# One decoder layer on eight Trainium2 cores: a table and a first product carried across stage borders, row turns moved among the ConvFFN units

## The chip, the cores and the metric

The kernel runs on the 8 cores of one Trainium2 chip. Each core has a TensorE (PE) for matrix products, a VectorE (DVE), a ScalarE (ACT) and a GpSimd (POOL) for elementwise work, a SyncE (SP) that issues transfers, and 16 DMA engines. The cores share nothing here: each works on its own rows with the same weights. The metric is the device time of the slowest core in microseconds (us), as the median of several runs.

## The reference, cut to what matters

Per core there are 17 tiles of 128 rows: 2048 rows of one prompt and 16 samples of 8 rows. One layer computes:

```
h  = rms_norm(x) * (1 + scale_m) + shift_m
z  = h @ w_in                        # -> s5_u | gm_u | gm_v | g_a | g_b
y5, h_last = s5_scan(s5_u, state)    # 32 groups of 16 channels, 64 complex states each
y_a = glu(gelu(y5));  y_b = (u * mix(v)) @ w_gm_out
x  = x + gate_m * ((sig(g_a)*y_a + sig(g_b)*y_b) @ w_out)
h2 = rms_norm(x) * (1 + scale_f) + shift_f
up = h2 @ w_up                       # 5632 columns
conv = b + full[t]*w0 + full[t+1]*w1 + full[t+2]*w2   # full = past rows, then up
x  = x + gate_f * ((gelu(conv_gate) * conv_val) @ w_down)
y  = rms_norm(x);  new conv state = the last two rows of full
```

The S5 scan is done in chunks of 8 rows. The state that each chunk adds (S) is a product on TensorE; S is then turned by tables of cosines and sines of the chunk's angle (256 chunks, 16 pairs of groups), scanned with a real decay, turned back, and multiplied out by TensorE.

## The kernel before, in words

There are five stages, one after the other. Each is a block of five instruction streams, one per engine, whose order is written out by hand with semaphores, and each ends with all engines meeting.

**Front** (`stage_front`). DVE computes the powers of the S5 decay with many small operations, then `wp_group` and `lc_group`, each in four quarters (four products of 128x512 and four sums of 64x512), which build the matrices LA, KC and LC. PE turns the input tiles by blocks of four (`turn`, released by `diag`, which needs `modulation`, which needs the four `mod` products), and projects them (`proj`). `evict` writes hT, odd columns by DVE with a quarter between two of them, even ones by ACT. DVE's `table_angle` and ACT's `table` make four tables of angles; SP stores each to a scratch tensor in HBM (L178) and waits for the last (L179, L180). POOL loads weights and computes the rows of gates (L204 to L212).

**S5** (`stage_s5`). SP loads the tables back in eight pieces of two pairs (L819, two slots). Per piece n, PE computes S (`la`, L908), DVE multiplies it by the table (L1084, L1085), frees S, combines into M, scans into G, multiplies back and writes HS (L1110, L1111). P, Q, M and G are one buffer each, so that a piece begins only when the HS of the one before is written. POOL's first load of gate weights waits for the first table piece. PE's `y` turns HS into outputs, which ACT takes through a gelu.

**Mix** (`stage_mix`) holds the gMLP and the merge of the branches. It is not touched.

**Out** (`stage_out`). Per tile PE computes two products of 512 columns (L1648) and turns the row of two tiles before (L1657). DVE adds the residual and norms (L1690 to L1712), ACT takes the squares and copies the turned rows to hT (L1675). POOL loads the first two pairs of up weights (`load_wu`).

**ConvFFN** (`stage_ffn`). PE walks a list of units. An up unit is 16 products of 512 columns for one chunk of 128 columns of `up` ("g" for the gate half, "v" for the value half, L1892), or 16 of 136 columns for the samples ("s", L1885). Part 0 is 1024 rows, then 8 down units of 44 products (L1904), then part 1 with the samples, then six tail units that turn the state rows (L1912), then 9 down units. A unit u takes PSUM slot u % 4 and waits until unit u - 4 is done, which DVE tells by `s_free`. After each up unit ACT applies tap 2 (L1929), DVE taps 1 and 0 (L1999 to L2008; for the samples L2018 to L2029), ACT the gelu (L1945), and POOL multiplies gate by value (L1795, L1799). The tail rows go through two halves of the buffer `yt`, each free again when its transfer has landed (L2075, SP's L1859 and L1860). The first down unit after them waits for PSUM and for all products of POOL (`s_at` 66). POOL begins the stage with five operations on the past rows (L1814 to L1820), for which ACT's first tap waits.

The units before:

```
units = (UP_A + UP_B0 + [("down", t) for t in range(8)] + UP_B + [("tail", b) for b in range(6)] +
         [("down", t) for t in range(8, 17)])
...
if b == 0:
    e.wait_ge(s_free, at[("up", 1, 21, "s")] + 1)
```

## Time and profile before

| what | value |
|---|---|
| time, median of 3 runs (each) | 1161.84 us (1161.52, 1161.84, 1317.27) |
| the profiled execution's own time | 1164.58 us |
| its span, slowest core (core 1) | 1163.0 us |
| spans of the 8 cores | 1146.6 to 1163.0 us |
| busy on core 1: PE, DVE, ACT, POOL | 1048.0, 764.0, 498.0, 301.5 us |
| mean granted TensorE clock, by core | 0.939 to 0.952 |

The profile is one execution, told on its slowest core. A granted clock of 1.00 is TensorE's level of 2.4 GHz and 0.50 its level of 1.2 GHz. The stages of core 1 begin at about 0, 167, 274, 569 and 649 us.

### The profile page before, as it was taken

To read this page: it belongs to the slowest core of one execution; us is meant where nothing else is said; L and a number is where in the kernel's file an instruction comes from. 1 tells how busy PE (TensorE), PEld (TensorE's weight loads), DVE (VectorE), ACT (ScalarE), POOL (GpSimd) and SP (SyncE) were. 2 spreads that over 40 slices of the span, in tenths; PEclk is the share of its full clock that TensorE was granted. 3 is DMA by queue.
4 is the path that set the end of the run, shared out by engine and by line. 5 is a ranking of instruction groups with operands and counts; after the bars stand their busy time and mean duration, and the time that the engine had idled before them with its cause. 6 is when DMAs were issued, how large, how long until landed. Compare 5 with 4: busy or idle time off the path is not lost. (4 is left out here: it accounts for less than half of the span.)

```text
span 1163.0 us, 18966 instructions; the slowest of 8 cores (1146.6 to 1163.0 us)
## 1 busy us (share of the span) xinstructions
PE 1048.0 (90%) x6544; PEld 558.9 (48%) x6544; DVE 764.0 (66%) x1228; ACT 498.0 (43%) x729; POOL 301.5 (26%) x271
## 2 busy tenths in 40 slices
PE   2499936888999989999999799999999999997996
PEld 2486623445655535444444344444444554554443
DVE  6767759994556635555599577777324999996322
ACT  2635532554344435544355444455113555551111
POOL 4011102214100111210000355554224445441322
PEclk9889965678999989999999799999999999998998
DMA  9876257937200244572399399995124455520232
GB/s 151 197 151 149 39 187 146 188 75 83 61 2 2 32 42 69 76 138 65 138 244 253 110 130 131 131 132 74 73 103 128 61 72 73 74 37 27 91 109 91
DMA packets 133803, 120.23 MB, mean 103 GB/s; under 512 B 35620, under 2 KB 117316, under 8 KB 133676
## 3 DMA queue, kind: packets, MB, share of 16 engines
q0 software_dynamic: 102576, 52.47, 35.6%
q1 hardware_dynamic: 31132, 66.53, 17.5%
q8 instruction: 54, 0.88, 0.3%
q14 instruction: 41, 0.34, 0.1%
HBM read 147.28 MB, written 23.61 MB: 147 GB/s over the span
## 5 line engine op out<-in xcount | busy, mean ns | idle before, releaser
L1892 PE MATMUL pp<-hT,gy_region 128*128 128x512 bf16 (+1 forms) x1408 | 310.4, 381 | 1.6 <-PEq L1611 1.6
L1892 PEld LDWEIGHTS pp<-hT,gy_region 128*128 128x128 bf16 x1408 | 136.6, 98 | 166.3 <-issue 5.6
L1904 PE MATMUL pp<-wdn,aT 128*128 128x512 bf16 x748 | 163.5, 382 | 2.3 <-DVEq L2078 2.3
L1795 POOL TENSOR_TENSOR aT<-Cg,Cv 128x1024 bf16<-128x1024 f32 (+1 forms) x44 | 103.4, 2350 | 121.8 <-DVE Cv L2002 65.8
L1904 PEld LDWEIGHTS pp<-wdn,aT 128*128 128x128 bf16 x748 | 73.5, 98 | 91.6 <-issue 4.8
L1956 ACT ACTIVATE junk<-x1t 128x1024 bf16<-128x1024 f32 x17 | 18.0, 1057 | 148.0 <-POOL x1t L1807 148.0
L1929 ACT ACTIVATE Cv<-pp,bcv,wc 128x1024 f32<-128x1024 f32 (+1 forms) x44 | 53.0, 1205 | 64.8 <-PE pp L1892 64.8
L1807 POOL TENSOR_TENSOR x1t<-x1t,yt 128x512 f32<-128x512 f32 x34 | 43.0, 1265 | 133.1 <-DVE yt L2045 133.0
L1929 ACT ACTIVATE Cg<-pp,bcv,wc 128x1024 f32<-128x1024 f32 (+1 forms) x44 | 53.0, 1205 | 52.6 <-PE pp L1892 52.6
L1549 DVE SCALAR_TENSOR_TENSOR tB<-tB,tZ 128x512 f32<-128x512 f32 (+1 forms) x40 | 24.4, 611 | 77.8 <-ACT tZ L1435 77.5
L1367 PE MATMUL pp<-hT,wga 128*128 128x512 bf16 (+1 forms) x320 | 67.0, 353 | 3.8 <-DMA wyb<-w_gm_out 3.8
L1382 PE MATMUL pp<-hT,wgb 128*128 128x512 bf16 (+1 forms) x320 | 65.4, 347 | 0.0
L2045 DVE TENSOR_TENSOR yt<-pp,gf_bc 128x512 f32<-128x512 f32 x34 | 23.4, 688 | 57.2 <-PE pp L1904 54.2
L1648 PE MATMUL pp<-wo_gated,mergedT 128*128 128x512 bf16 x256 | 57.5, 379 | 1.6 <-PEq L1250 1.6
L1186 POOL DMA_DIRECT2D gy_region<-w_up x22 | 20.5, 933 | 127.0 <-DVE xtB L1690 92.1
L908 PE MATMUL pp<-uT,LA 32*128 32x272 bf16 x256 | 26.9, 389 | 25.1 <-DVE fin_s L1089 13.3
L1945 ACT ACTIVATE Cg<-Cg 128x1024 f32<-128x1024 f32 (+1 forms) x44 | 46.2, 1051 | 7.0 <-DVE Cg L2008 6.2
L1367 PEld LDWEIGHTS pp<-hT,wga 128*128 128x128 bf16 x320 | 29.1, 99 | 35.0 <-issue 5.6
L1999 DVE SCALAR_TENSOR_TENSOR Cg<-pp,wc,Cg 128x1023 f32<-128x1023 f32 x22 | 28.2, 1283 | 26.3 <-ACT Cg L1929 26.3
L1431 ACT ACTIVATE tA<-pp 128x512 f32<-128x512 f32 (+1 forms) x40 | 21.4, 534 | 55.5 <-PE pp L1367 55.5
L1382 PEld LDWEIGHTS pp<-hT,wgb 128*128 128x128 bf16 x320 | 29.0, 98 | 30.2
L2050 DVE RECIPROCAL rs_all<-rs_all 128x1 f32<-128x1 f32 x17 | 2.8, 164 | 57.2 <-ACT rs_all L1958 57.2
(335 smaller groups left out, 1899.5 us busy)
## 6 DMA issues: line engine op xcount, KB each, us to landing
gy_region<-w_up POOLq DMA_DIRECT2D x44, 512.0 KB, 7.6
xt<-x SPq DMA_DIRECT2D x17, 512.0 KB, 11.1
...
```

The costliest lines, as they stand in the source:

```text
L908: ins = e.matmul(pb[2 * ri + par][:, 0:NCH], LA[rows, q, s_, ri, :], uT[rows, q, s_, :], start=(s_ == 0), stop=(s_ == 7), tile_position=(3 ...
L1367: ins = e.matmul(pb[0][:, 0:tn], wga[r][:, k, :], hT[:, k, t0:t0 + tn], start=(k == 0), stop=(k == 7))
L1382: ins = e.matmul(pb[1][:, 0:tn], wgb[r][:, k, :], hT[:, k, t0:t0 + tn], start=(k == 0), stop=(k == 7))
L1549: e.scalar_tensor_tensor(bb[:, 0:tn], bb[:, 0:tn], 1.0, z[:, 0:tn], ALU.add, ALU.mult).then_inc(s_br, 1)
L1648: ins = e.matmul(pb[2 * (t % 2) + h], mergedT[:, k, t * 128:(t + 1) * 128], w[:, k, h * 512:(h + 1) * 512], start=(k == 0), stop=(k == 7))
L1795: e.tensor_tensor(aT[:, i, 0:m], Cg[n % 2][:, 0:m], Cv[n % 2][:, 0:m], ALU.mult).then_inc(s_at, 1)
L1807: e.tensor_tensor(x1t[m % 2][:, sl], x1t[m % 2][:, sl], yt[:, sl], ALU.add).then_inc(s_yr, 1)
L1892: ins = e.matmul(ps[:, c0:c0 + n_], W[:, k, half, :], h2T[:, k, t0 + c0:t0 + c0 + n_], start=(k == 0), stop=(k == 7))
L1904: ins = e.matmul(ps[:, h * 512:(h + 1) * 512], aT[:, kc, loc:loc + 128], wdn[:, kc, h * 512:(h + 1) * 512], start=(kc == 0), stop=(kc == 21))
L1929: e.activation(C[:, 0:m], pp[at[un] % 4][:, halo:halo + m], AF.Identity, bias=bcv[:, c:c + 1], scale=wc[:, c, 2:3]).then_inc(s_tap, 1)
L1945: e.activation(Cg[n % 2][:, 0:m], Cg[n % 2][:, 0:m], AF.Gelu_apprx_tanh).then_inc(s_ge, 1)
L1999: e.scalar_tensor_tensor(C[:, 1:NA], ps[:, 0:NA - 1], wc[:, c, 1:2], C[:, 1:NA], ALU.mult, ALU.add).then_inc(s_t1, 1)
```

## The change

It has six parts.

1. The first of the four tables stays in a buffer K.E0 that both stages see. SP neither stores nor loads it; table pieces 2 to 7 go through the two halves of the same buffer. DVE's pieces 0 and 1, and POOL's first load of gate weights, no longer wait for a load.
2. The first `la` moves from the start of the S5 stage to the end of PE's stream in the front.
3. `lc_group(3)`, late on DVE, becomes `lc_last` on POOL: four products of 128x512 and four differences of 64x512, placed behind the first load of gate weights. `lc_group(0)` takes the place of `wp_group(2)` ahead of `modulation`, and `wp_group(2)` goes in quarters between the evictions of block 0 (`wp_group` is split into `wp_quarter`, with the same operations).
4. In the S5 stage the four pair buffers swap roles from piece to piece, and the wait for HS and the final states moves from the end of a piece to behind the first three operations of the next.
5. The past row operations move to the start of POOL's stream in the out stage. The first two up units of the ConvFFN run on PE in the out stage's last two steps, one ahead of each of the last two turns; the PSUM slot becomes (u + 3) % 4.
6. Four of the six tail units move into part 1 of the ConvFFN, behind chunks 11, 13, 17 and 19, with DVE's two copies each (`tail_rows`) behind that chunk's sample convolution. Two tail units stay at the end.

The diff, cut (left out are the splitting of `wp_group`, declarations of semaphores, the removed text of what moves, and further places where `% 4` becomes `(... + 3) % 4`):

```diff
@@ -101,7 +101,7 @@
-        E = [mk("E%d" % i, [128, 1024]) for i in range(2)]
+        E = [K.E0[:, i, :] for i in range(2)]
@@ -172,12 +173,12 @@
-                for qq in range(4):
+                for qq in range(1, 4):
...
-                e.wait_ge(s_to[0], 64)
-                e.wait_ge(s_to[1], 64)
+                e.wait_ge(s_to[0], 48)
+                e.wait_ge(s_to[1], 48)
@@ -194,6 +195,22 @@
+
+                def lc_last():
+                    lv = [hT[:, 2 * i:2 * i + 2, 1536:2048].bitcast(F32).rearrange("p s (a b) -> p s a b", a=16) for i in range(4)]
+                    e.wait_ge(s_lcz, 1)
+                    e.wait_ge(s_CT, 10)
+                    e.wait_ge(s_wc, 4)
+                    e.wait_ge(s_ap, 1)
+                    for i, (A_, C_) in enumerate(((APr, CTr), (APi, CTi), (APr, nCTi), (APi, CTr))):
+                        e.tensor_tensor(lv[i], p2(A_, 7), w2(C_[:]), ALU.mult).then_inc(s_lc, 1)
+                    for ri in range(2):
+                        for gi in range(2):
+                            sl = slice(gi * 64, (gi + 1) * 64)
+                            e.wait_ge(s_lc, 4)
+                            if ri or gi:
+                                e.wait_ge(s_lcd, 2 * ri + gi)
+                            e.tensor_tensor(K.LC[sl, 6:8, ri, :, gi * 16:(gi + 1) * 16], lv[2 * ri][sl], lv[2 * ri + 1][sl], ALU.subtract).then_inc(s_lcd, 1)
@@ -204,7 +221,10 @@
                         e.wait_ge(s_rrow, j)
+                    if j == 0:
+                        lc_last()
                     e.dma_start(out=rbad[:], in_=K.bada.rearrange("(o n) -> o n", o=1)[:, cs].to_broadcast([17, 512])).then_inc(s_rb, 16)
+                    e.wait_ge(s_lcd, 4)
                     e.wait_ge(s_rev, j + 1)
@@ -353,6 +373,15 @@
+                e.wait_ge(s_ua, 17)
+                e.wait_ge(s_la, 8)
+                e.wait_ge(s_kc, 12)
+                for ri in range(2):
+                    for s_ in range(8):
+                        for i in range(2):
+                            rows = slice(32 * i, 32 * i + 32)
+                            e.matmul(pb[2 * ri + i][:, 0:NCH], K.LA[rows, 0, s_, ri, :], uT[rows, 0, s_, :],
+                                     start=(s_ == 0), stop=(s_ == 7), tile_position=(32 * i, 0))
@@ -404,6 +433,8 @@
+                    if b == 3:
+                        e.wait_ge(s_lcd, 4)
                     for k in range(0, 8, 2):
...
@@ -568,7 +607,7 @@
-                        e.wait_ge(s_wp, 3 if jg < 2 else 4)
+                        e.wait_ge(s_wp, 2 + jg)
@@ -704,8 +746,8 @@
                 ts(ph2[:, 1, :], ph2[:, 0, :], 16.0, None, ALU.mult)
+                lc_group(0)
                 kc(1)
-                wp_group(2)
                 modulation()
@@ -730,7 +772,7 @@
                     diag(t)
-                evict(0, lc_quarter, 0)
+                evict(0, wp_quarter, 2)
                 kc(2)
@@ -754,7 +796,6 @@
                 table_angle(2)
-                lc_group(3)
                 table_angle(3)
@@ -786,8 +827,8 @@
-        E = [mk("E_%d" % i, [128, 2, 512]) for i in range(2)]
-        P, Q, M, G = (mk("%s_pair" % nm, [128, 2, 512]) for nm in "PQMG")
+        E = [K.E0[:, :, i * 512:(i + 1) * 512] for i in range(2)]
+        PQMG = [mk("pair%d" % i, [128, 2, 512]) for i in range(4)]
@@ -816,12 +857,10 @@
                 def tables(n):
-                    e.dma_start(out=E[n % 2][:], in_=K.scr_tab[:, :, 2 * n:2 * n + 2, :].rearrange("p r a c -> p r (a c)")).then_inc(s_tab[n % 2], 16)
+                    e.dma_start(out=E[n % 2], in_=K.scr_tab[:, :, 2 * n:2 * n + 2, :].rearrange("p r a c -> p r (a c)")).then_inc(s_tab[n % 2], 16)
...
                     e.dma_start(out=pst, in_=K.scv[:, b * 1408:(b + 1) * 1408]).then_inc(s_past, 16)
-                tables(0)
-                tables(1)
                 e.dma_start(out=g2r, in_=K.g2.rearrange("(o n) -> o n", o=1).to_broadcast([17, D])).then_inc(s_g2, 16)
@@ -878,7 +917,6 @@
                     e.dma_start(out=K.modrow[:, c0:c0 + 512], in_=m).then_inc(s_mo[i % 2], 16)
-                e.wait_ge(s_tab[0], 16)
                 load(4)
@@ -898,8 +936,7 @@
-                    if n:
-                        e.wait_ge(s_Sfree, n)
+                    e.wait_ge(s_Sfree, n)
@@ -969,7 +1006,6 @@
-                la(0)
@@ -1077,10 +1113,11 @@
-                    e.wait_ge(s_tab[n % 2], 16 * (n // 2 + 1))
-                    e.wait_ge(s_sps, n + 1)
+                    P, Q, M, G = PQMG if n % 2 == 0 else PQMG[2:] + PQMG[:2]
+                    if n >= 2:
+                        e.wait_ge(s_tab[n % 2], 16 * (n // 2))
...
-                        e.wait_ge(s_v, n_v)
+                        e.wait_ge(s_sps, n)
@@ -1088,6 +1125,9 @@
                     e.wait_ge(s_v, pq)
+                    if n:
+                        e.wait_ge(s_HS, 2 * n)
+                        e.wait_ge(s_fp, 2 * n)
                     m0 = done(e.tensor_tensor(M[:, 0, :], P[:, 0, :], Q[:, 1, :], ALU.add))
@@ -1111,9 +1151,6 @@
-                    if n < 7:
-                        e.wait_ge(s_HS, 2 * n + 2)
-                        e.wait_ge(s_fp, 2 * n + 2)
@@ -1630,7 +1669,17 @@
-
+                tmp = yg[:, 0:704].rearrange("p (c n) -> p c n", n=16)
+                p0, p1 = K.pastT[:, :, 1:17, 0], K.pastT[:, :, 1:17, 1]
+                w0 = K.wc[:, :, 0:1].to_broadcast([128, 44, 16])
+                w1 = K.wc[:, :, 1:2].to_broadcast([128, 44, 16])
+                e.memset(K.pastT[:, :, 0, :], 0.0).then_inc(K.s_fpast, 1)
+                e.tensor_tensor(tmp, p0, w0, ALU.mult).then_inc(K.s_fpast, 1)
+                e.wait_ge(K.s_fpast, 2)
+                e.tensor_tensor(p0, p1, w1, ALU.mult).then_inc(K.s_fpast, 1)
+                e.wait_ge(K.s_fpast, 3)
+                e.tensor_tensor(p0, p0, tmp, ALU.add).then_inc(K.s_fpast, 1)
+                e.tensor_tensor(p1, p1, w0, ALU.mult).then_inc(K.s_fpast, 1)
@@ -1649,6 +1698,17 @@
                     t = step - 2
+                    if step > NT - 1:
+                        half = step - NT
+                        if half == 0:
+                            e.wait_ge(s_ev, 8)
+                            e.wait_ge(K.s_wu[0], 32)
+                        else:
+                            e.wait_ge(s_gx, 2)
+                        for c0 in (0, 512):
+                            for k in range(8):
+                                ins = e.matmul(pp[3 - 3 * half][:, c0:c0 + 512], K.wu[0][:, k, half, 0:128], hT[:, k, c0:c0 + 512], start=(k == 0), stop=(k == 7))
+                        ins.then_inc(K.s_fps, 1)
                     if t >= 0:
@@ -1689,6 +1749,7 @@
                             else:
+                                e.wait_ge(K.s_fpast, 5)
                                 e.tensor_tensor(yg[:, sl], pb[2 * (t % 2) + h], K.gm_s[:, sl], ALU.mult).then_inc(s_gx, 1)
@@ -1762,8 +1823,11 @@
-        UP_B = [("up", 1, i, w) for i in range(1, 22) for w in "gvs"]
-        units = (UP_A + UP_B0 + [("down", t) for t in range(8)] + UP_B + [("tail", b) for b in range(6)] +
+        TAIL_AFTER = {11: 0, 13: 3, 17: 1, 19: 4}
+        TAILS = [0, 3, 1, 4, 2, 5]
+        TAIL_NEEDS = {0: 7, 3: 9, 1: 15, 4: 17, 2: 21, 5: 21}
+        UP_B = [un for i in range(1, 22) for un in [("up", 1, i, w) for w in "gvs"] + ([("tail", TAIL_AFTER[i])] if i in TAIL_AFTER else [])]
+        units = (UP_A + UP_B0 + [("down", t) for t in range(8)] + UP_B + [("tail", b) for b in TAILS[4:]] +
...
@@ -1854,10 +1907,11 @@
-                for b in range(11):
-                    e.wait_ge(s_co, b + 1)
-                    e.dma_start(out=K.pcv[:, b * 512:(b + 1) * 512], in_=so[b % 2][0:2]).then_inc(s_cout[b % 2], 16)
-                    e.dma_start(out=K.scvo[:, b * 512:(b + 1) * 512], in_=so[b % 2][2:34]).then_inc(s_cout[b % 2], 16)
+                for n in range(11):
+                    e.wait_ge(s_co, n + 1)
+                    c0 = (2 * TAILS[n // 2] + n % 2) * 512
+                    e.dma_start(out=K.pcv[:, c0:c0 + 512], in_=so[n % 2][0:2]).then_inc(s_cout[n % 2], 16)
+                    e.dma_start(out=K.scvo[:, c0:c0 + 512], in_=so[n % 2][2:34]).then_inc(s_cout[n % 2], 16)
@@ -1870,7 +1924,9 @@
-                    ps = pp[u % 4]
+                    if u < 2:
+                        continue
+                    ps = pp[(u + 3) % 4]
@@ -1906,8 +1962,7 @@
                         b = un[1]
-                        if b == 0:
-                            e.wait_ge(s_free, at[("up", 1, 21, "s")] + 1)
+                        e.wait_ge(s_free, at[("up", 1, TAIL_NEEDS[b], "s")] + 1)
                         for c in range(8 * b, min(8 * b + 8, 44)):
@@ -1926,7 +1981,7 @@
-                    e.activation(C[:, 0:m], pp[at[un] % 4][:, halo:halo + m], AF.Identity, bias=bcv[:, c:c + 1], scale=wc[:, c, 2:3]).then_inc(s_tap, 1)
+                    e.activation(C[:, 0:m], pp[(at[un] + 3) % 4][:, halo:halo + m], AF.Identity, bias=bcv[:, c:c + 1], scale=wc[:, c, 2:3]).then_inc(s_tap, 1)
...
@@ -2051,6 +2106,23 @@
+                def tail_rows(b):
+                    j = TAILS.index(b)
+                    u = at[("tail", b)]
+                    e.wait_ge(s_tp, j + 1)
+                    for h in range(2):
+                        n = 2 * j + h
+                        if n == 11:
+                            continue
+                        if n < 2:
+                            e.wait_ge(s_yr, 16)
+                        else:
+                            e.wait_ge(s_cout[n % 2], 32 * (n // 2))
+                        ins = e.tensor_copy(so[n % 2], pp[(u + 3) % 4][0:34, h * 512:(h + 1) * 512])
+                        ins.then_inc(s_co, 1)
+                    e.wait_ge(s_co, min(2 * j + 2, 11))
+                    e.nop().then_inc(s_free, 1)
+
@@ -2061,21 +2133,10 @@
-                for b in range(6):
-                    u = at[("tail", b)]
-                    e.wait_ge(s_tp, b + 1)
-                    for h in range(2):
-                        s = 2 * b + h
-                        if s == 11:
-                            continue
-                        if s < 2:
-                            e.wait_ge(s_yr, 16)
-                        else:
-                            e.wait_ge(s_cout[s % 2], 32 * (s // 2))
-                        ins = e.tensor_copy(so[s % 2], pp[u % 4][0:34, h * 512:(h + 1) * 512])
-                        ins.then_inc(s_co, 1)
-                    e.wait_ge(s_co, min(2 * b + 2, 11))
-                    e.nop().then_inc(s_free, 1)
+                    if i in TAIL_AFTER:
+                        tail_rows(TAIL_AFTER[i])
+                for b in TAILS[4:]:
+                    tail_rows(b)
```

## Rows read from the trace of the kernel before

**Rows 1.** The page: the chain that ended last, shares of the span by line.

```profile
PE pp L1892 23%; PE pp L1904 14%; PE pp L1885 1%; DVE Cv L2005 1%; DVE Cg L2005 1%; DVE Cg L2008 0%; DVE Cv L2008 0%; DMA s_conv<-yt 0%; DVE yt L2075 0%; DVE Sg L2018 0%; DVE Sg L2022 0%; DVE Sv L2022 0%; PE pp L1912 0%; DVE Sg L2029 0%; POOLq L1775 0%
```

**Rows 2.** Timeline, front's end: start, length, what; in brackets idle before, releaser.

```profile
150.79 0.69 DVE L578 TENSOR_TENSOR wvt<-APr,CTr 128x512 f32<-128x512 f32 x1
...
156.41 2.55 DVE L473 TENSOR_TENSOR xt<-F 128x1024 f32<-128x1024 f32 x2
...
155.43 2.19 ACT L403 ACTIVATE xt<-xt,nhalf 128x1024 f32<-128x1024 f32 x2
160.19 2.29 ACT L403 ACTIVATE xt<-xt,nhalf 128x1024 f32<-128x1024 f32 x2 [2.57 <-DVE xt L603]
```

**Rows 3.** Timeline of the S5 stage's start, core 1, then core 4.

```profile
166.98 3.81 PE L908 MATMUL pp<-uT,LA 32*128 32x272 bf16 x32 [11.81 <-PEq L46]
...
174.27 1.22 DVE L1084 TENSOR_TENSOR P_pair<-pp,E 128x1024 f32<-128x1024 f32 x1 [7.14 <-DMA E<-scr_tab]
...
179.24 1.23 DVE L1084 TENSOR_TENSOR P_pair<-pp,E 128x1024 f32<-128x1024 f32 x1 [8.25 <-DMA E<-scr_tab]
```

**Rows 4.** Timeline of the front before the first turn, DVE, then PE.

```profile
50.99 0.69 DVE L559 TENSOR_TENSOR KC<-pp,bm 128x512 bf16<-128x512 f32 x1 [5.71 <-PE pp L250]
...
56.93 0.44 DVE L524 TENSOR_TENSOR modT<-pp,bg 128x272 f32<-128x272 f32 x1
...
51.86 0.95 PE L233 MATMUL pp<-cT,wad 128*128 128x17 bf16 x32 [0.18 <-DMA wad<-w_ada]
58.40 10.36 PE L290 MATMUL pp<-dg,xt 128*128 128x128 f32 x64 [5.59 <-DVE dg L635]
```

**Rows 5.** Timeline of the front, a POOL operation beside two of DVE.

```profile
97.79 1.26 POOL L210 TENSOR_TENSOR mod_row<-mod_row,bada_row 17x512 f32<-17x512 f32 x1 [15.65 <-ACT mod_row L433]
...
97.33 0.29 DVE L635 TENSOR_SCALAR dg<-ident,rs_all 128x128 f32<-128x128 f32 x1 [0.46 <-DVE rs_all L631]
97.53 0.16 DVE L631 RECIPROCAL rs_all<-rs_all 128x1 f32<-128x1 f32 x1
97.79 1.34 DVE L635 TENSOR_SCALAR dg<-ident,rs_all 128x128 f32<-128x128 f32 x1
```

**Rows 6.** Timeline inside the S5 stage, DVE and PE.

```profile
184.83 1.22 DVE L1084 TENSOR_TENSOR P_pair<-pp,E 128x1024 f32<-128x1024 f32 x1 [0.31 <-DVE fin_p L1113]
...
242.76 0.65 PE L960 MATMUL pp<-HS,LC 128*32 128x272 bf16 x8 [0.93 <-DVE HS L1111]
```

**Rows 7.** Timeline, PE, from the out stage's first products to the ConvFFN's.

```profile
569.30 10.52 PE L1648 MATMUL pp<-wo_gated,mergedT 128*128 128x512 bf16 x48 [1.61 <-PEq L1250]
...
643.64 1.01 PE L1657 MATMUL pp<-identb,hrB 128*128 128x128 bf16 x8 [5.12 <-DVE hrB L1712]
646.64 1.01 PE L1657 MATMUL pp<-identb,hrB 128*128 128x128 bf16 x8 [1.99 <-DVE hrB L1712]
649.21 31.07 PE L1892 MATMUL pp<-hT,gy_region 128*128 128x512 bf16 x130 [1.56 <-PEq L1611]
```

**Rows 8.** Table by stretch: span, us; busy PE, PEld, DVE, ACT, POOL; clock; DMA.

```profile
650.00:652.00 2.00, 2.00 (x6) 0.76 (x5) 0.00 (x0) 0.00 (x0) 1.85 (x2) 0.50 0.83 277
```

**Rows 9.** Loads of up weights: one in the timeline, then landing times of L1187.

```profile
666.60 0.95 POOL L1186 DMA_DIRECT2D gy_region<-w_up  x1 [0.42 <-issue]
...
DMA to landing us min/median/max: 7.6/7.8/26.6
```

**Rows 10.** ConvFFN part 1: PE in the chain, DVE's timeline, then what follows.

```profile
903.72 6.91 PE pp L1892 x32
910.63 0.95 PE pp L1885 x16
...
1003.77 1.27 DVE L2005 SCALAR_TENSOR_TENSOR Cg<-pp,wc,Cg 128x1018 f32<-128x1018 f32 x1
...
1011.55 1.27 DVE L2005 SCALAR_TENSOR_TENSOR Cg<-pp,wc,Cg 128x1018 f32<-128x1018 f32 x1
...
1059.51 1.28 DVE L2075 COPY yt<-pp 34x512 f32<-34x512 f32 x2 [0.76 <-PE pp L1912]
...
1057.61 6.20 PE L1912 MATMUL pp<-ident,tail 128*34 128x128 f32 x40 [4.62 <-DVE tail L2026]
...
1066.86 5.52 PE L1904 MATMUL pp<-wdn,aT 128*128 128x512 bf16 x17 [2.26 <-DVEq L2078]
...
1059.30 0.47 POOL L1799 TENSOR_TENSOR aT<-Sg,Sv 128x134 bf16<-128x134 f32 x1 [0.71 <-ACT Sg L1949]
```

75 lines of the change are left out of this document (39 added, 36 removed).

## The prediction, made before the result was known

> **What bounds the kernel.** I read the busy shares first, then the slices, then the chain. PE is busy 1048.0 of 1163.0 us. The chain [rows 1] ends in the ConvFFN, PE nearly all of it: its products must run, so a change can only gain where PE stands still or its granted clock is at half. The timeline shows four such places that the change touches: 5.6 us before the first turn [rows 4], 11.8 us at the border of front and S5 with DVE idle for 7.1 us more [rows 3], the border of out stage and ConvFFN [rows 7], and the tail units [rows 10]. The mix stage, 274 to 569 us, stays as it is. Numbers are core 1's, the slowest.
>
> **The sum's base.** The profiled execution took 1164.58 us (span 1163.0 and 1.6 around it), 2.74 above the median of 1161.84. Terms are taken off 1164.58, and the 2.74 at the end.
>
> **Front's beginning.** DVE idles 5.71 us ahead of kc(1) [rows 4]. lc_group(0), a group like the one at 150.79 to 156.4 [rows 2], takes 5.6 and fills that hole, so modulation no longer stands behind wp_group(2) and starts when the last `mod` product is done, 52.8 instead of 56.93 [rows 4]: 4.1 us earlier. But the eight POOL operations of lc_last begin behind their weight load, near 54.3. A POOL operation on 512 elements took 1.26, and a DVE operation begun with it took 1.34 instead of 0.29: it ended with POOL's, plus its own time [rows 5]. So from 54.3 to about 66 (eight by 1.26 and DVE's turns between) each such DVE operation waits up to 1.1. Three of the four dg operations fall in: the fourth ends near 58.7, 1.0 before the old one. Then the quarters of wp_group(2), eight operations, collide with the last four of POOL, about 4 by 0.9, against a gain at the start of turn(0) of 1.0 to 1.5 and some 2 us in which DVE used to wait for PE. Net: 0.2 gained. Bounds: 4.1 if nothing is blocked, -3.5 if all the 10.1 us of POOL stop DVE (4.1 less 10.1, with 2.5 hidden). POOL's own queue: the row load behind lc_last goes out near 66 and is wanted at 78, so it is covered; had it not been, row(1) would move with it.
>
> **Front's end.** lc_group(3) lies between table_angle(2) and (3): 5.6 us of DVE go [rows 2]. Next late is ACT: it ended the third pair of sines at 155.43 + 2.19 = 157.6, and could then start the last at once, not at 160.19. 2.6 gained, minus a little as four table stores now follow closely: 2.5 (2.0 to 2.7). PE's first `la` (3.81 at half clock [rows 3]) begins when the last u is written near 155.5 and ends near 159.3, under those sines and stores. If that cover were gone it would cost 3.8.
>
> **Start of S5.** DVE's first product began at 174.27, 7.3 after the stage's start, 7.14 of it waiting for the first table piece [rows 3]. Now it needs neither load nor product: it begins 0.3 behind the border. 7.0 gained (6.5 to 8.1; core 4 waited 8.25 [rows 3]). POOL's load of gate weights moves along with DVE, and so does the load of table piece 2, so their distance to use stays.
>
> **Pair buffers.** Ahead of each of seven pieces DVE waited 0.31 for its own last results [rows 6]. The wait now stands behind three operations and costs nothing: 7 by 0.31 = 2.2. But near piece 5 PE had only 0.93 of wait for HS left [rows 6]; beyond that PE and its clock are late. I take 1.5 (0.9 to 2.2).
>
> **Out stage and first unit.** Two units of 16 products at the full rate, 10.52/48 = 0.219 per product [rows 7], are 3.5 each, less their overlap 3.46. The first fits into the 5.12 us before the turn of tile 15, the second begins behind that turn and delays the last turn by about 0.9; with that turn at 0.6 instead of 1.01 [rows 7] the stage ends 0.25 later. The ConvFFN has two units less: 6.9. And the clock: after 5.12 idle the two turns took 1.01 and the first ConvFFN products ran at 0.50 [rows 8]; 130 products took 31.07 [rows 7] where 130 by 0.216 are 28.1, a loss of 3.0. With PE busy in the gap the longest idle is about 1.6, and after 1.61 of idle the 48 products at 569.30 ran at the full rate [rows 7]. I count 2.4 of the 3.0. Sum 6.9 + 2.4 - 0.25 = 9.1 (6.6 to 9.6). What hides the rest: POOL's five past row operations, ahead of ACT's first tap before, run at 569 to 576 where POOL is idle and DVE mostly reads PSUM. Nothing in SP's queue moves. POOL's third load of up weights (issue 666.60 [rows 9]) waits for the second pair of units and for POOL's first product; both come about 6.5 earlier, it goes out near 660, its second half lands 7.8 later [rows 9] near 669, and PE wants it at 670.2. Covered by one us only.
>
> **Tails.** DVE's length per chunk of part 1 is 7.78, PE's 6.91 + 0.95 = 7.86 [rows 10]: DVE is as full as PE. Each moved tail puts two copies, 1.28 and about 0.15 of semaphores, on DVE, and eight transposes on PE, 0.95 at the full clock (estimated from 6.20 for 40, partly at half). DVE is later: 4 by 1.43 less 10 by 0.08 of slack = 5.0 to 5.7, I take 5.3. At the end, before, PE went from the last conversion of the samples (1057.4) to the first down product at 1066.86: 9.5. Now it has twelve transposes, 1.74 + 0.85 + 0.15 = 2.75, about as long as POOL's last product, 1059.77 [rows 10]. 6.7 gained, 5.3 paid: 1.4 (-1.5 to 3). A tail unit also takes a PSUM slot, so PE may stall up to half a us per tail; DVE is later anyway, so that costs nothing more. The tail rows' stores were never further than 3 us from their copies and are now 14 us apart.
>
> **Added waits.** evict(3) on ACT and DVE waits for lc_last, done 60 us before. The first up unit on PE waits for the first up weights, issued behind tile 6, ten tiles before; even at 26.6 [rows 9] they are there. DVE's tile 16 waits for the past rows, done 60 us before. Behind each stands the rest of its stage, so that a late one would count in full; none is near. The tail unit's wait is for a chunk four before its own.
>
> **Sum.** 0.2 + 2.5 + 7.0 + 1.5 + 9.1 + 1.4 = 21.7. 1164.58 - 21.7 = 1142.9, less 2.74: 1140.1. I say 1140, 1.9% faster. A measurement of this kernel tells about 2%, 23.2 us, from no change: 1138.6 is the border.
>
> **The Trainium skill on POOL and DVE.** After the row of 1.34 above comes a rule: "SBUF — State Buffer", section "Who interferes with whom", has it that a GpSimd operation and a DVE operation with two SBUF inputs take one pair of ports as a lock for the whole instruction. The dg row agrees with a block to the end. By that rule all sixteen operations would be strictly one after the other, which is the lower bound above, and the time would be that of rival 2.
>
> **Rivals.**
> 1. *POOL's group costs DVE little, and the parts come in at their upper ends.* Front's beginning 2.5, pair buffers 2.2, tails 2.5 in place of 0.2, 1.5 and 1.4: 4.1 more, 1136. For it: DVE waits for PE between evictions in turn(0). Against: the 1.34 row.
> 2. *POOL's group blocks DVE on the front's path.* Front's beginning -3.5 in place of 0.2, and 1.2 more because turn(0), begun and stopped, stays longer at half clock: 1145. For it: the same row. Against: DVE has idle time in turn(0).
> 3. *The tail units cost more than they return, and DVE stays the bound.* If each moved tail costs 2.2 of DVE (a wait for a store or for PE between the copies), 8.8 less 0.8 is 8.0 against 6.7: -1.3 for 1.4, 1143. For it: DVE is full. Against: nothing is near its due time.
> 4. *Slower: up weights come late.* The load wanted at 670.2 has one us of slack. If loads in this stretch landed in 26.6, as one of six did [rows 9], the first would be there at 661 + 26.6 = 687.6: PE stands 17.4 and loses 2.4 of clock. Each next pair is issued when its slot is free and wanted four units, 13.8, later: 0.9 + 26.6 - 13.8 = 13.7 of standing each. The gain is gone with the second late pair (33.5 against 21.7), and three make 47: 1187. It decides from a landing of 9 us for the first. Against: those 26.6 lay among the out stage's tile loads, and the median is 7.8.
> 5. *The change doesn't do what it says*: the table stays, but the border waits for a store anyway. It does, in both; that is in the term for the front's end.
>
> **Chances.** Forecast with its bounds 0.50, rival 1 0.23, rival 2 0.14, rival 3 0.10, rival 4 0.03. Some 0.15 of the forecast's and all of rival 1 lie below 1138.6: faster 0.38. Slower 0.03, within 2% 0.59. The range takes in rivals 1 to 3: 1134 to 1147.
>
> **What would show it.** Right: the S5 stage begins 2.5 to 3 earlier and DVE's first product 0.3 behind it; no idle 0.31 ahead of L1084's successor; two groups of 16 L1892-like products between the last turns, and the first ConvFFN products at clock 1.00; DVE without idle from chunk 11 on and its samples' last copy 5 us later relative to chunk 11; 2.8 us from there to the down product. The front's part shows in the start and end of turn(0), and in dg and wvt operations of 1.0 and more while POOL runs. Wrong: turn(0) ending over 3 us later, PE idle ahead of the fifth ConvFFN chunk's products, or half clock in part 1.

## The result and the profile after

The changed kernel was faster than the kernel before by 1.1%: ratio 0.9886, 95% interval 0.9858 to 0.9915. It rests on three executions of the changed kernel (1146.98, 1148.06 and 1150.36 us) and five of the kernel before (1159.16 to 1162.58); where cores of an execution ran at a lower clock than the rest (three of the changed kernel's six, hence their median of 1163.26, one of the kernel before's six, and cores 4 to 7 in k1 to k4 below), their time is not compared. A second measurement on another chip gave 0.9877 (0.9832 to 0.9922), median 1149.13. Forecast were 1140 us and a range of 1134 to 1147: the direction was right, and the size came out 8 to 9 us short, outside the range.

The profiled execution took 1150.36 us. The spans of its cores, before against after:

| core | 0 | 1 | 2 | 3 | 4 | 5 | 6 | 7 | mean |
|---|---|---|---|---|---|---|---|---|---|
| before | 1152.6 | 1163.0 | 1146.6 | 1149.9 | 1160.5 | 1149.0 | 1150.8 | 1161.5 | 1154.2 |
| after | 1138.3 | 1145.2 | 1148.8 | 1145.9 | 1140.3 | 1134.4 | 1134.8 | 1139.3 | 1140.9 |

I read ten points that both kernels have from the timeline of PE or DVE, and took means over the cores. The last eight cut the span into the stretches of the table; the first two are used further down. They are: the start of the first product of `dg` and `xt` (first turn), the first product of the samples' turn behind it (its end), the last product of the front's projections, DVE's first product of an S5 piece, the first mix product (`wGM`), the first product of the out stage, the first ConvFFN product behind the last turn of `hrB`, the first down product, the last conversion of the samples' rows, and the first down product behind it.

| stretch | before | after | gained, mean | gained, core 1 | forecast |
|---|---|---|---|---|---|
| start to the end of the projections | 155.0 | 159.2 | -4.2 | -6.1 | 0.2 |
| from there to DVE's first S5 product | 17.3 | 9.4 | 7.9 | 9.8 | 2.5 + 7.0 |
| S5 | 99.4 | 98.0 | 1.4 | 1.5 | 1.5 |
| mix (not touched) | 289.7 | 291.1 | -1.4 | 2.6 | 0 |
| out stage | 79.9 | 80.3 | -0.4 | -0.4 | -0.25 |
| ConvFFN part 0 | 161.9 | 154.0 | 7.9 | 8.7 | 9.3 |
| down to the last conversion of the samples | 245.4 | 250.8 | -5.4 | -5.4 | -5.3 |
| from there to the down product | 9.9 | 2.9 | 7.0 | 6.7 | 6.7 |
| rest | 95.7 | 95.2 | 0.5 | 0.4 | 0 |

The first row stands out. There DVE makes four products `dg`, each a scaled identity, with which PE scales and turns the first tiles ("first turn"). The front's beginning in the timeline of core 1, DVE, then POOL, then PE (these answer to [rows 4] and [rows 5]):

```profile
54.32 0.44 DVE L555 TENSOR_TENSOR modT<-pp,bg 128x272 f32<-128x272 f32 x1
...
55.35 4.41 DVE L674 TENSOR_SCALAR dg<-ident,rs_all 128x128 f32<-128x128 f32 x1
...
59.94 1.22 DVE L674 TENSOR_SCALAR dg<-ident,rs_all 128x128 f32<-128x128 f32 x1
...
55.58 1.07 POOL L206 TENSOR_TENSOR hT<-APr,CTr 128x512 f32<-128x512 f32 x1
...
58.62 1.05 POOL L206 TENSOR_TENSOR hT<-APi,CTr 128x512 f32<-128x512 f32 x1
59.81 5.48 POOL L213 TENSOR_TENSOR LC<-hT 64x512 bf16<-64x512 f32 x4
...
53.13 1.01 PE L253 MATMUL pp<-cT,wad 128*128 128x17 bf16 x32 [4.57 <-DMA wad<-w_ada]
59.91 0.77 PE L310 MATMUL pp<-dg,xt 128*128 128x128 f32 x2 [5.77 <-DVE dg L674]
61.30 0.77 PE L310 MATMUL pp<-dg,xt 128*128 128x128 f32 x2 [0.63 <-DVE dg L674]
...
64.11 9.32 PE L310 MATMUL pp<-dg,xt 128*128 128x128 f32 x58 [0.64 <-DVE dg L674]
```

Modulation is early, as intended: `modT` at 54.32 and not at 56.93 [rows 4]. Then the first `dg` takes 4.41 us where a free one takes 0.29 [rows 5]. It ends at 59.76, when the last of POOL's four products is done (58.62 + 1.05 = 59.67). The next three take 1.22 each, beside POOL's four differences (1.37 each). PE starts the first turn at 59.91 and stops for each `dg`. On seven of the eight cores the first `dg` took 4.40 to 4.48. On the eighth, core 2, it took 1.14, but the operation ahead of it, the second of modulation, took 4.74 instead of 0.30. That row begins 0.48 us ahead of GpSimd's first product (54.88 and 55.36), while GpSimd issues a load; what starts the hold is not shown.

The S5 border, PE, DVE and ACT of core 1 (against [rows 2, 3]):

```profile
161.26 3.38 PE L383 MATMUL pp<-uT,LA 32*128 32x272 bf16 x32
...
170.60 1.23 DVE L1121 TENSOR_TENSOR pair<-pp,E 128x1024 f32<-128x1024 f32 x1
...
157.79 2.19 ACT L432 ACTIVATE xt<-xt,nhalf 128x1024 f32<-128x1024 f32 x2
...
161.59 4.26 ACT L432 ACTIVATE xt<-xt,nhalf 128x1024 f32<-128x1024 f32 x4
```

The 7.14 that DVE waited for a table piece are gone, and PE's first S5 products lie under ACT's last sines.

The out stage's end and the first ConvFFN products, PE, core 1, then core 2 (against [rows 7]):

```profile
630.57 3.62 PE L1710 MATMUL pp<-hT,gy_region 128*128 128x512 bf16 x16
635.85 0.61 PE L1717 MATMUL pp<-identb,hrB 128*128 128x128 bf16 x8 [1.67 <-DVE hrB L1773]
636.30 3.62 PE L1710 MATMUL pp<-hT,gy_region 128*128 128x512 bf16 x16
639.75 0.61 PE L1717 MATMUL pp<-identb,hrB 128*128 128x128 bf16 x8
641.77 18.51 PE L1948 MATMUL pp<-hT,gy_region 128*128 128x512 bf16 x85 [1.41 <-PEq L1650]
663.58 56.71 PE L1948 MATMUL pp<-hT,gy_region 128*128 128x512 bf16 x262 [0.93 <-DMA gy_region<-w_up]
...
665.68 54.51 PE L1948 MATMUL pp<-hT,gy_region 128*128 128x512 bf16 x244 [2.91 <-DMA gy_region<-w_up]
```

The two units stand between the turns, the longest idle is 1.67, the turns take 0.61 and not 1.01, and 85 products take 18.51, 0.218 each: the full rate from the first one. But PE stands for the third up weights, 0.93 us here and 2.91 on core 2; five cores show such a stall, 0.24 to 2.91. Part 0 took 152.9 on the three cores without one.

Part 1's end, DVE, then POOL, then PE, core 1 (against [rows 10]):

```profile
1029.63 1.26 DVE L2084 TENSOR_TENSOR Sg<-Sg,pastT 128x34 f32<-128x34 f32 x1
...
1032.46 1.28 DVE L2060 SCALAR_TENSOR_TENSOR Cg<-pp,wc,Cg 128x1018 f32<-128x1018 f32 x1 [0.27 <-DVE yt L2121]
...
1040.25 1.27 DVE L2060 SCALAR_TENSOR_TENSOR Cg<-pp,wc,Cg 128x1018 f32<-128x1018 f32 x1
...
1028.50 2.34 POOL L1859 TENSOR_TENSOR aT<-Cg,Cv 128x1018 bf16<-128x1018 f32 x1 [4.25 <-DVE Cv L2063]
...
1040.81 1.11 PE L1941 MATMUL pp<-hT,gy_region 128*128 128x136 bf16 x16
1046.97 2.72 PE L1967 MATMUL pp<-ident,tail 128*34 128x128 f32 x12 [5.05 <-DVE tail L2081]
1049.48 25.68 PE L1960 MATMUL pp<-wdn,aT 128*128 128x512 bf16 x111
```

A chunk of DVE is still 7.79 long (1040.25 - 1032.46), with tail copies between chunks; at the end 12 transposes of 2.72 stand where 40 of 6.20 stood, and the down products follow at once.

### The profile page after: what moved, and what is told of

It reads as the page before. It is cut to its first block and busy times, and to the rows that moved or that the text cites. A ratio compares the mean times of both kernels' runs of the same rounds, so it can differ in the third digit from the quotient of the medians.

```text
span 1148.8 us, 18974 instructions; the slowest of 8 cores (1134.4 to 1148.8 us)
## 1 busy us (share of the span) xinstructions
PE 1038.7 (90%) x6544; PEld 552.0 (48%) x6544; DVE 764.1 (67%) x1220; ACT 495.9 (43%) x729; POOL 311.2 (27%) x279
## 5 line engine op out<-in xcount | busy, mean ns | idle before, releaser
L1948 PE MATMUL pp<-hT,gy_region 128*128 128x512 bf16 (+1 forms) x1376 | 302.5, 380 | 5.4 <-DMA gy_region<-w_up 2.9
L1948 PEld LDWEIGHTS pp<-hT,gy_region 128*128 128x128 bf16 x1376 | 132.9, 97 | 166.4 <-issue 8.9
L310 PE MATMUL pp<-dg,xt 128*128 128x128 f32 x256 | 33.4, 292 | 9.1 <-DVE dg L674 9.1
L1223 POOL DMA_DIRECT2D gy_region<-w_up x22 | 20.6, 936 | 71.2 <-DVE xtB L1750 37.1
```

Of the source, the lines that this page charges most:

```text
L310: ins = e.matmul(pb[g % 3][:, tt * 128:(tt + 1) * 128], xt[t % NX][:, k * 128:(k + 1) * 128], dg[t % 4][:], start=True, stop=True)
L1948: ins = e.matmul(ps[:, c0:c0 + n_], W[:, k, half, :], h2T[:, k, t0 + c0:t0 + c0 + n_], start=(k == 0), stop=(k == 7))
```

## Experiments

In the recorded expectations turn(0) is the first turn, part B the up units of part 1, and D8 the first down product behind them. Two theories of the front's loss: **A**, GpSimd's group holds VectorE's operations; **B**, the modulation's transfers or TensorE's clock. The means of the eight cores for all kernels that touch it:

| kernel | first turn | its end | projections end | DVE's first S5 product |
|---|---|---|---|---|
| before | 57.8 | 67.6 | 155.0 | 172.3 |
| changed | 59.6 | 72.9 | 159.2 | 168.6 |
| changed, second chip | 59.8 | 72.8 | 159.5 | 169.1 |
| k1, group on VectorE | 55.6 | 65.0 | 152.5 | 164.1 |
| k2, after four `dg` | 55.0 | 65.5 | 153.0 | 162.5 |
| k2 again, third chip | 54.7 | 65.1 | 152.7 | 162.2 |
| k3, after four evictions | 55.3 | 64.4 | 156.7 | 166.4 |
| k4, products spaced | 56.4 | 69.0 | 155.8 | 165.3 |
| k12, behind row 1's loads | 55.0 | 64.9 | 158.6 | 168.4 |

k1 to k4 ran on one chip, and their whole times are means of its cores 0 to 3 over all executions (before: 1153.0). The changed kernel did not run on that chip, so what the expectations say of whole times against it can't be judged there. On cores 0 to 3 of the second chip the changed kernel was 11.3 under the kernel before.

**k1: the group back on VectorE.**

```
-                    if j == 0:
-                        lc_last()
...
                 table_angle(2)
+                lc_group(3)
                 table_angle(3)
```

> The changed kernel, with the last C-power group alone put back to VectorE, where it stood before the change (between the third and the fourth table angle); everything else of the change stays. Theory A (GpSimd's four products, queued one behind the other, hold VectorE's first diagonal product for 4.4 us, and its four differences slow the other three): turn(0) starts at about 55 us instead of 59.6 (mean of the eight cores), the last projection of the front ends some 8 us earlier than in the changed kernel (about 151 to 152), and the last table sines 2.7 us later than there beside that end; the whole comes out 4 to 5 us faster than the changed kernel (about 1145 against 1149). Rival B (turn(0) and the rows behind it are late because of the modulation's transfers or TensorE's clock): the last projection still ends within 1 us of 159 and the whole is 2 to 3 us slower than the changed kernel, since the group stands in front of the last table again.

Theory A holds: the first turn starts 4.0 us earlier than in the changed kernel and the projections end 6.7 earlier (8 were expected). B fell here. The border to S5 is 11.6 and not 9.4: the group in front of the last table costs 2.2. Cores 0 to 3: 1138.8, 14.2 under the kernel before. So the reordering without GpSimd's group is worth 2.5 at the end of the projections (155.0 to 152.5), and the group takes 6.7.

**k2: the group after the four diagonal products.**

```
                     e.wait_ge(s_ap, 1)
+                    e.wait_ge(s_dg, 4)
                     for i, (A_, C_) in enumerate(...):
```

> The changed kernel; GpSimd starts the last C-power group only after VectorE's first four diagonal products. Theory A: the first diagonal product takes 1.2 us and not 4.4, turn(0) starts at 54 to 56 us; the group now lies beside VectorE's quarters and evictions of the first samples, which lose 2 to 5 us; sum 2 to 6 us faster than the changed kernel at the end of the projections. Rival B: turn(0) keeps its start within 1 us of 59.6 and nothing moves. Rival C (the collision costs VectorE the same wherever it falls): turn(0) is early, but the last projection ends within 1 us of 159.

Timeline of its first chip, core 1: DVE, POOL, PE.

```profile
53.33 0.29 DVE L675 TENSOR_SCALAR dg<-ident,rs_all 128x128 f32<-128x128 f32 x1
...
57.75 0.81 DVE L685 TENSOR_SCALAR hT<-pp,modT 128x512 bf16<-128x512 f32 x1 [2.73 <-PE pp L311]
58.47 1.35 DVE L574 TENSOR_TENSOR wvt<-APr,pastT 128x512 f32<-128x512 f32 x1
59.74 1.75 DVE L574 TENSOR_TENSOR wvt<-APi,pastT 128x512 f32<-128x512 f32 x1
...
55.17 1.06 POOL L207 TENSOR_TENSOR hT<-APr,CTr 128x512 f32<-128x512 f32 x1 [1.63 <-DVE dg L675]
...
53.76 7.67 PE L311 MATMUL pp<-dg,xt 128*128 128x128 f32 x48 [1.64 <-DVE dg L675]
```

`dg` takes 0.29, where 1.2 was expected. Three of the four products now run beside DVE's wait of 2.73 for PE and its first eviction. The quarters still pay (1.35 and 1.75 for 0.68), the evictions from PSUM, 0.80 to 0.81, do not. The projections end 6.2 earlier than in the changed kernel: just above what was expected, and rival C is out for this place. Cores 0 to 3: 1135.2, 17.8 under before.

**k3: the group after the first four evictions.** (`e.wait_ge(s_evd, 4)` in that line's place.)

> The changed kernel; GpSimd starts the last C-power group only when VectorE has evicted its four halves of the first four samples (after turn(0), beside the second K matrices and the second set of diagonal products). Theory A: turn(0) starts at 54 to 56 us and ends near 67.6 as in the kernel before; what the collision takes from VectorE there lies beside TensorE's modulation rows, so the projections end 4 to 7 us ahead of the changed kernel and the whole is 3 to 6 us faster. Rival C (the same cost wherever it falls): turn(1) is late by 4 us in the place of turn(0) and the projections end within 1 us of 159.

The first turn started at 55.3, as expected, and ended at 64.4, earlier than expected; the projections gained 2.5, less than the 4 to 7. Two waits of TensorE between the turn's end and there grew against k2, in the mean of the cores: that for weights from 1.6 to 4.0, and that for the next block's `dg`, again beside the group, from nothing to 1.6. PE of core 1, then POOL:

```profile
74.58 1.89 PE L354 MATMUL pp<-wad,cT 128*17 128x512 bf16 x8 [2.92 <-DMA wad<-w_ada]
...
97.47 3.57 PE L354 MATMUL pp<-wad,cT 128*17 128x512 bf16 x8 [6.12 <-DMA wad<-w_ada]
...
76.89 0.59 POOL L227 DMA_DIRECT2D bada_row<-b_ada  x1
79.13 1.26 POOL L231 TENSOR_TENSOR mod_row<-mod_row,bada_row 17x512 f32<-17x512 f32 x1 [1.65 <-DMA bada_row<-b_ada]
...
81.48 0.93 POOL L222 DMA_DIRECT2D wad<-w_ada  x1
```

The bias row stands behind the group in GpSimd's queue and went out at 76.89; the row waited for it, and the next weights left at 81.48, where in the second run of k2 they left at 77.92 on the same core. Cores 0 to 3: 1138.7.

**k4: a wait between the four products.**

```
                     for i, (A_, C_) in enumerate(...):
+                        if i:
+                            e.wait_ge(s_lc, i)
```

> The changed kernel; GpSimd waits on a semaphore between the four products, each for the one before, so that VectorE's waiting product can come in between two of them; same work at the same place. Theory A with the lock kept over operations that follow without a gap: the first diagonal product takes 1.2 to 1.5 us in the place of 4.4, turn(0) starts 2.5 to 3.5 us earlier (56 to 57 us), the whole 1 to 3 us faster. If the pair is released after each operation anyway and something else holds the product, nothing moves (turn(0) within 0.5 us of 59.6).

DVE and POOL of core 1:

```profile
55.58 1.45 DVE L676 TENSOR_SCALAR dg<-ident,rs_all 128x128 f32<-128x128 f32 x1
...
57.21 1.01 DVE L676 TENSOR_SCALAR dg<-ident,rs_all 128x128 f32<-128x128 f32 x1
...
55.86 1.08 POOL L208 TENSOR_TENSOR hT<-APr,CTr 128x512 f32<-128x512 f32 x1
57.08 1.06 POOL L208 TENSOR_TENSOR hT<-APi,CTi 128x512 f32<-128x512 f32 x1
```

The same work at the same place, but 1.2 apart and not 1.02: the first `dg` takes 1.45 and not 4.41, and the turn starts 3.2 earlier. So VectorE was not held by one operation for 4.4 us, but by four that followed without a gap. The projections still end 3.3 later than without the group (k1). Cores 0 to 3: 1138.1.

**after_again, k5, k6, k7** ran on one chip (before: median 1162.32).

> The changed kernel once more, on the chip of the three kernels sent with it, so that their stages have one of the same chip beside them. The stage lengths of its first trace should come again within 1 us each (first turn at 59.6, projections end 159.2, last sines to S5's first product 9.4, S5 98, output stage 80.3 to the ConvFFN's part 0, part 0 154.0 and more, part B 174.9, last output half to D8 2.9).

Each stage came again within 0.6 us.

**k5: SyncE's loads out of the hand-over.** In the ConvFFN `e.wait_ge(s_ps, 24)` stands in front of the loads of gates and x1.

> The changed kernel; SyncE fetches the ConvFFN's gates and the first tiles of x1 only after TensorE has finished 24 of part 0's units, so that nothing of it competes with the up weights at the hand-over. Theory A (third up weights late because those loads run beside them): the stalls of 0.24 to 2.91 us that five of the eight cores showed on the third up weights are gone, part 0 takes 152.9 us on every core (mean 154.0 before), the mean end 1.1 us earlier and the slowest core up to 4 us. Rival B (late by the load's own latency, 12.4 us from issue): the stalls stay within 1 us, and the time is that of the changed kernel within 1 us.

Ratio to before 0.9989 (0.9968 to 1.001): the change's gain was gone. PE of core 0:

```profile
660.49 69.23 PE L1949 MATMUL pp<-hT,gy_region 128*128 128x512 bf16 x314 [2.52 <-DMA gy_region<-w_up]
741.39 63.80 PE L1949 MATMUL pp<-hT,gy_region 128*128 128x512 bf16 x282 [11.67 <-DMA gy_region<-w_up]
```

The third weights still come 2.52 late on this core (and 1.25 on another), so the theory that the stalls are gone without SyncE's loads fell. And the loads put into the running up stage cost 11.67 us at a later pair, 5.57 to 12.53 over the eight cores: part 0 took 164.7 in the mean. That is the recorded fourth rival, brought about by hand.

**k6: all six tails at the end.** `TAIL_AFTER = {}`, `TAILS = [0, 1, 2, 3, 4, 5]`, and all of them behind the last up unit.

> The changed kernel with all six state-row units back behind the last up unit; everything else of the change stays. If the recorded sum was right: part B 5.5 us shorter (169.4), from the last output half to D8 9.9 us in the place of 2.9, the end 1.5 us later. Rival (the turned units cost TensorE inside part B as much as they save): the end within 0.5 us of the changed kernel's.

From the first down product to the last conversion 245.4 (5.4 less), from there to the down product 9.4 (6.5 more): 1.1 slower, where 1.5 was expected. Ratio 0.9911 (0.988 to 0.9941), an interval that overlaps with the changed kernel's, so that the whole time tells nothing of it.

**k7: no rotation of the pair buffers.**

```
+                    if n:
+                        e.wait_ge(s_HS, 2 * n)
+                        e.wait_ge(s_fp, 2 * n)
```

(in front of each piece's first product, with `P, Q, M, G = PQMG` in every piece, and taken out behind the third operation.)

> The changed kernel without the rotation of the pair buffers: each piece waits again for the eight products of the one before it. If the recorded sum was right: S5 takes 1.4 to 1.5 us longer (99.4 in the place of 98.0), all else as it was, the end 1.4 us later. Rival (the buffers' waits were hidden behind TensorE, which sets S5): S5 stays within 0.4 us of 98.0.

S5 took 98.4 against 97.9 in after_again. That difference decides nothing: k6, whose S5 is the changed kernel's, took 98.4 on the same chip. The seven pieces ahead of the last one do tell the kernels apart. The time from DVE's first product to its first of the eighth piece was, in the mean of the cores, 79.4 us before, 77.9 in k7, and 77.0 and 77.1 in after_again and k6. So the rotation is worth about 0.8 there, where 1.4 was expected. The stretch behind the eighth piece's start gives 1.0 back (19.9 before, 20.9 in the changed kernel, 20.6 in k7). Ratio 0.989 (0.9845 to 0.9935). The first products of the first two pieces, core 1, of k7 and then of the changed kernel on the same chip:

```profile
167.90 1.23 DVE L1123 TENSOR_TENSOR pair<-pp,E 128x1024 f32<-128x1024 f32 x1
...
178.25 1.23 DVE L1123 TENSOR_TENSOR pair<-pp,E 128x1024 f32<-128x1024 f32 x1
```

```profile
169.09 1.22 DVE L1121 TENSOR_TENSOR pair<-pp,E 128x1024 f32<-128x1024 f32 x1
...
179.25 1.22 DVE L1121 TENSOR_TENSOR pair<-pp,E 128x1024 f32<-128x1024 f32 x1
```

A piece takes 10.35 in k7, 10.16 in the changed kernel and 10.56 before (184.83 - 174.27 [rows 3, 6]). On this first piece half of the 0.40 is the rotation, over all seven a third. The rest lies in something else that differs between k7 and before; the change also dropped other waits at that place, and no run took these apart.

**k2_second, k10, k11, k12** ran on a third chip (before: median 1161.74).

> The kernel in which GpSimd starts the last C-power group only after VectorE's first four diagonal products, once more, to have it on one chip with the three sent beside it. First turn at 55, projections' end at 153, S5's first product at 162.5 (means of eight cores), ratio to the kernel before 0.983 (0.980 to 0.986): some 0.5% faster than the changed kernel.

Median 1140.19, ratio 0.9831 (0.9792 to 0.987): 1.7% under the kernel before, the lowest ratio of this study. The interval overlaps with that of the changed kernel; in the mean of the cores it was 1133.5 (lower clocks left out as above), against 1138.8 for k11 on the same chip.

**k10 and k11: the third up weights issued ahead of GpSimd's first product** (k10 with the group as in k2, k11 alone).

```
                 for i in range(22):
+                    if i == 0:
+                        load_up(NW)
-                    if i % 2:
+                    if i % 2 and i > 1:
                         load_up(i // 2 + NW)
```

> The group after the four diagonal products, and GpSimd issues the third pair of up weights of the ConvFFN ahead of its first product instead of behind it. Theory A (the third weights are late because they are issued late: GpSimd first waits for and computes its first product of 2.4 us, while the slot has been free for 3): issue 3 us earlier, no stall on the third weights on any core, part 0 152.9 us on all of them, mean end 1.0 us and slowest core 2 to 3 us earlier than the same kernel without it. Rival B (the queue is busy with other transfers until 650 whatever the issue): the stalls remain within 0.5 us.

> The changed kernel with the earlier issue of the third up weights alone. Theory A: part 0 of the ConvFFN 152.9 us on every core in the place of 153.6 to 154.0 in the mean and 157.6 at worst; end of the mean core 0.7 to 1.1 us earlier, everything else as in the changed kernel (first turn 59.7). Rival B: nothing moves by 0.5 us.

Issue was some 3 us earlier, and the stalls remained: in k10 on five cores, up to 4.00, part 0 155.1 in the mean; in k11 1.26 on one (and 0.15 at the next pair on another), part 0 153.2. Medians 1142.86 and 1147.61. An earlier issue alone does not remove the stalls. Core 1 of k10, PE, POOL:

```profile
660.18 60.12 PE L1951 MATMUL pp<-hT,gy_region 128*128 128x512 bf16 x270 [4.00 <-DMA gy_region<-w_up]
...
642.93 0.87 POOL L1224 DMA_DIRECT2D gy_region<-w_up  x1 [40.78 <-PE pp L1951]
643.79 0.88 POOL L1225 DMA_DIRECT2D gy_region<-w_up  x1
```

16.4 us from the second issue to PE's start.

**k12: the group behind the second row's loads**, with k11's edit.

> The group on GpSimd moved one step further down its queue, behind the loads of the second modulation row (near 85 us, where GpSimd waits 16 us for ScalarE), with the early issue of the third up weights. Theory A (the cost is where VectorE's operations lie on TensorE's path): first turn 55, its end 64.5, and since TensorE's rows and projections there wait less for VectorE, the projections end at 150 to 153, 1 to 3 us ahead of the variant behind the diagonal products. Rival C (the collision costs VectorE the same wherever it falls): projections' end within 0.5 us of 153 or later.

The turn started at 55.0 and ended at 64.9, but the projections ended at 158.6: rival C holds here. Core 1, DVE, POOL, PE:

```profile
77.69 4.22 DVE L618 TENSOR_TENSOR wvt<-APr,nCTi 128x512 f32<-128x512 f32 x1
...
77.25 1.07 POOL L206 TENSOR_TENSOR hT<-APr,CTr 128x512 f32<-128x512 f32 x1
...
101.41 3.76 PE L271 MATMUL pp<-CP,gy_region 128*128 128x128 f32 x16 [8.70 <-DVE KC L599]
```

A quarter of 0.68 fell behind the four products and took 4.22, on all eight cores (4.22 to 4.24). VectorE's wait is not there to hide it, and TensorE stood 8.70 for VectorE later (in the mean of the cores 6.3 for KC, against 1.9 in the second run of k2). GpSimd was idle there, which said nothing on whether VectorE was. Median 1146.37.

**k13 and k14: the down weights' pieces two chunks, which are four up units, later** (first piece issued 27.4 us into the ConvFFN and not 15.5; k13 with the group as in k2, k14 also with k10's edit).

```
-                    if i % 2 == 0 and 2 <= i < 18:
-                        load_wdn(i // 2 - 1)
+                    if i % 2 == 0 and 4 <= i < 20:
+                        load_wdn(i // 2 - 2)
```

> The group after the four diagonal products, and in the ConvFFN GpSimd issues each piece of the down weights two up units later, so that none is under way beside the third up weights. Theory C (the first piece of down weights, 704 KB issued 2.9 us behind the third up weights on the same queue, shares its transfer time): no stall on the third up weights on any core, part 0 152.9 us on all, mean end 1.0 us earlier than the same kernel without it. Theory D (the third up weights are late for a reason outside this core's queue, such as the other cores' loads at the same moment): stalls of 0.2 to 4 us on two to five cores remain, part 0 stays at 153.5 to 155 in the mean.

> The same with the third up weights also issued ahead of GpSimd's first product (3 us earlier). Theory C: as the other, no stall. Theory D: stalls remain on two to five cores; if both this and the other still show them, neither issue time nor this core's own transfers beside it set the arrival.

Part 0 was 154.0 in the mean in k13, with stalls of 0.93 to 1.62 on five cores; in k14 no core waited for the third weights, and part 0 was 152.8 to 152.9 on seven cores and 153.2 on the eighth. That both edits are needed is not shown. The second load of the third pair has 9.6 us from its issue until TensorE wants it, and 12.4 with the early issue. It landed after 8.1 to 11.0 us in k13 and 9.0 to 11.0 in k14, but also after 8.0 to 11.9 in k1 to k4, on the same chip, without either edit. So in k14 the early issue alone could have covered every core. It did not on the chip of k10 and k11, where the load took 9.4 to 16.2 and 9.0 to 13.5. No run there moved the down weights. And the number of cores with a stall changes between executions of the same code: five in the first profile of the changed kernel, four in its second, two in the second of k2. Core 0 of k14, PE:

```profile
640.35 152.11 PE L1951 MATMUL pp<-hT,gy_region 128*128 128x512 bf16 x704 [1.41 <-PEq L1651]
```

The whole times show no gain over k2: medians 1156.94 for k13 and 1147.61 for k14, ratios 0.9899 (0.9813 to 0.9986) and 0.9834 (0.9749 to 0.9919). In the last 100 us of the profiled execution two neighbouring cores had a granted clock of 0.81 where the others had 1.00, and k13 showed the same on four:

```profile
core 4: us, PE busy (x) PEld busy (x) DVE busy (x) ACT busy (x) POOL busy (x), PEclk, DMA share, GB/s
1065.00:1105.00 40.00, 39.73 (x151) 16.62 (x153) 10.63 (x15) 5.62 (x12) 8.71 (x7) 0.81 0.25 92
```

Why these cores were clocked down stays open.

## Why the prediction was wrong, point by point

**The front's beginning is the step that failed.** The prediction said that each such VectorE operation "waits up to 1.1", and that the net is "0.2 gained": 4.1 from an earlier modulation, less 3.9 for GpSimd's group. It was 4.2 lost in the mean and 6.1 on core 1, beyond the lower bound of -3.5. (By its own terms the net would have been -0.6 to -0.1: 1.0 to 1.5 and 2, less 3.6.) Two terms were mis-sized.

The larger is the group's price: 6.7 (k1) where 3.9 was counted. The other is the gain, right in kind: 2.5 us at the projections' end without GpSimd's group (k1), where 4.1 was the free end. The 4.1 was core 1's distance from its last `mod` product (52.81) to modulation (56.93) [rows 4]. In the mean of the cores these were 53.4 and 56.3, only 2.9 apart, and in the changed kernel modulation began at 53.8. On core 1 the last product itself came later in that kernel, at 54.14, as PE waited 4.57 for its weights. With 2.5 in place of 4.1 the lower bound would have been -5.1, and would have held. Its own sign of being wrong came: the turn ended more than 3 us later, at 72.9 and not 67.6.

In the group's price two things were missed. The price per meeting came from a row in which one POOL operation stood alone [rows 5], and the group is four without a gap: the first `dg` waited for all four (4.41), which k4 shows by parting them (1.45). And a blocked `dg` stops TensorE in the middle of the first turn. That turn took 13.3 us (72.9 - 59.6) and not 9.8, while the prediction let TensorE run and only the quarters be late. On core 1 the quarters came free (0.68 each), as GpSimd was done at 65.3.

The Trainium skill, "SBUF — State Buffer", section "Who interferes with whom", has whoever issues first take the shared pair "for the whole instruction". The rows go further: the hold was 4.41 and 4.22 us, the length of four instructions. By the same section a VectorE operation with one SBUF input is held only in a two-port mode; `dg`, with one SBUF tensor as input, was held (4.41), and which mode it ran in no run here shows. The evictions, which read PSUM, took 0.80 to 0.81 beside POOL and free of it.

The second rival (group blocks VectorE on the path, 1145) named the right mechanism, and had 0.14. It fell short of the 1147 to 1150 found: its term for the front was -3.5 and not -4.2, and it kept the forecast's other terms, of which border and part 0 came in lower.

**Border of front and S5.** 9.5 forecast, 9.8 on core 1, 7.9 in the mean. The mechanism and the size were right for core 1, where that stretch was the second longest of the eight before (19.1, the mean 17.3). k1 puts the group's part of it at 2.2, forecast 2.5.

**S5.** 1.4 for 1.5. The sum was right with its discount for PE being late: seven pieces gained 2.3 and the rest of the stage gave 1.0 back. The cause was right in part: the step put the whole gain down to the wait for own results, and by k7 that is about 0.8 of the 2.3.

**Out stage and first unit.** -0.4 for -0.25. Part 0 gained 9.0 on the cores without a stall (161.9 to 152.9) for 9.3 (6.9 + 2.4), and 7.9 in the mean: "covered by one us only" was the right worry, and the third weights were later than the 7.8 taken from [rows 9]: the second load landed after 8.3 to 12.3 us, on core 2 the latest. The fourth rival came true in kind for one pair out of eleven, with 0.24 to 2.91 us where it had 17.4, and not for all; the steady flow behind it kept up, and only k5 broke it.

**Tails.** -5.4 and 7.0 for -5.3 and 6.7, and k6 gives 1.1 back for the 1.4: mechanism and size came as forecast. One thing in the same rows was passed over. In 20 of the 22 chunks of part 1, on every core, DVE's product of 34 elements for `Sg` takes some 1.27 us, where the same for `Sv` takes 0.18. It ends (1029.63 + 1.26 = 1030.89) when GpSimd's product of 1018 elements does (1028.50 + 2.34 = 1030.84). In the kernel before it was 21 of 22. By these rows it is the front's hold again, 1.1 of DVE's 7.79 us per chunk, in the stretch where the tail copies cost 5.3 because DVE had no time left. Whether another order of DVE's operations would give it back, no run tried.

**The base.** All numbers were core 1's, and with its own terms that core gained 17.8, of which 2.6 came in the mix stage that nothing touched. That stage takes 286 to 296 us from core to core and changes between executions (its mean of the cores lies between 289.6 and 292.5 over all kernels here, with the same code, so the -1.4 of the table is no loss of the change), so another core was the slowest afterwards. Slowest to slowest is 14.2, mean to mean 13.3, and the ratio stands for 13.2. The forecast's terms came to 21.7. Of the 8.4 between that and the mean's 13.3, 4.4 lie in the front's beginning, 1.6 in the border, 1.4 in part 0 and 1.4 in the mix stage, together 8.8; the others give 0.4 back.

With the group behind the diagonal products (k2) the median is 1140.19, the forecast's number; its front gained 2.3 at the projections' end, so part of that agreement is two errors of opposite sign (2.1 more there, and less at the border and in part 0).
